# Order of loads and of the first ten group steps at the start of an eight-core transformer kernel

### What is the reference?

```python
mod = (silu(cond) @ w_ada + b_ada).reshape(9, 1024)      # w_ada is 1024 x 9216, f32
sh1, sc1, gt1, shm, scm, gtm, sh2, sc2, gt2 = mod
h = rmsnorm(x, norm_ffn1) * (1 + sc1) + sh1
x = x + 0.5 * gt1 * ((silu(h @ f1_gate) * (h @ f1_up)) @ f1_down)   # 1024 -> 2816 -> 1024
x = x + gtm * mixer(rmsnorm(x, norm_mix) * (1 + scm) + shm)
x = x + 0.5 * gt2 * swiglu(rmsnorm(x, norm_ffn2) * (1 + sc2) + sh2)
y = rmsnorm(x, norm_final)
```

### Which lines change?

All loads of the beginning are issued by GpSimd's queue, in one list: modulation pieces 2, 3, 0, 1, tile 1 of x, gate/up weights of groups 0 and 1, down weights of groups 0 and 1, piece 4, tile 2, piece 5, tiles 3 and 4, piece 6. SyncE loads only tile 0. Each tile from the list comes in two halves with a semaphore each. The first steps run as (0,0), (0,1), (1,0), (1,1), and from tile 2 on as before. For tiles 0 to 3 the down products of groups 0 and 1 are accumulated in one PSUM bank by four matmuls, and evicted once. The gate is scaled in two halves, after piece 4 and after piece 5. VectorE takes four of the eight squares of tile 1, and the first four products of tile 0 run before pieces 0 and 1 have landed. A fourth activation buffer (`actb`) is added, and piece 6 and those after it are multiplied from group 2 on.

```diff
@@ -159,8 +159,10 @@
         u_pj[key] = B.ring("pj", range(6), readers)
         plan.append(("pj",) + key)
 
-    def down(ph, g, t, dc):
+    def down(ph, g, t, dc, both=False):
         dn[ph, g, t, dc] = B.ring("dn", (4, 5, 6))
+        if both:
+            dn[ph, g - 1, t, dc] = dn[ph, g, t, dc]
         plan.append(("dn", ph, g, t, dc))
         if t == 4 and dc == 7 and g + 2 < NG:
             plan.append(("ld_d", ph, g + 2))
@@ -194,14 +196,15 @@
     stores["ks", 0, 4] = len(stores)
 
 
-    FIRST = [(g, t) for t in range(NT) for g in range(2)]
+    FIRST = ([(0, 0), (0, 1), (1, 0), (1, 1)] + [(g, t) for t in range(2, NT) for g in range(2)],
+             [(g, t) for t in range(NT) for g in range(2)])
     MIDDLE = [(g, t) for g in range(2, NG - 2) for t in range(NT)]
     LAST = ([(9, 0), (9, 1), (10, 0), (9, 2), (10, 1), (9, 3), (10, 2), (9, 4), (10, 3), (10, 4)],
             [(9, 0), (9, 1), (10, 0), (10, 1), (9, 2), (10, 2), (9, 3), (10, 3), (9, 4), (10, 4)])
 
-    SQ = {0: {(0, 1): (0, 2), (1, 1): (0, 3), (1, 2): (0, 4), (10, 1): (1, 0), (10, 2): (1, 1), (10, 3): (1, 2)},
+    SQ = {0: {(0, 2): (0, 3), (0, 3): (0, 4), (10, 1): (1, 0), (10, 2): (1, 1), (10, 3): (1, 2)},
           2: {(1, 0): (2, 2), (1, 1): (2, 3), (1, 2): (2, 4), (9, 2): (3, 0), (9, 3): (3, 1), (9, 4): (3, 2), (10, 4): (3, 3)}}
-    NM = {0: {(1, 1): (0, 2), (0, 2): (0, 3, 0), (1, 2): (0, 3, 4), (0, 3): (0, 4, 0), (1, 3): (0, 4, 4), (9, 3): (1, 0, 0), (10, 2): (1, 0, 4), (9, 4): (1, 1, 0),
+    NM = {0: {(1, 2): (0, 3), (1, 3): (0, 4), (9, 3): (1, 0, 0), (10, 2): (1, 0, 4), (9, 4): (1, 1, 0),
               (10, 3): (1, 1, 4), (10, 4): (1, 2)},
           2: {(0, 0): (2, 1), (0, 1): (2, 2, 0), (1, 1): (2, 2, 4), (0, 3): (2, 4, 0), (1, 3): (2, 4, 4), (10, 2): (3, 0, 0),
               (9, 3): (3, 0, 4), (10, 3): (3, 1, 0), (9, 4): (3, 1, 4), (10, 4): (3, 2)}}
@@ -211,20 +214,34 @@
 
 
         pend = []
-        order = FIRST + MIDDLE + LAST[ph // 2]
+        order = FIRST[ph // 2] + MIDDLE + LAST[ph // 2]
         for k, (g, t) in enumerate(order):
             fno[ph, g, t] = len(fsteps)
             fsteps.append((ph, g, t))
-            first = ph == 0 and g < 2 and t == 0
             sq, nm = SQ[ph].get((g, t)), NM[ph].get((g, t))
             soon = SQ[ph].get(order[k + 1]) if k + 1 < len(order) else None
-            todo = []
-            if not first:
+            early = ph == 0 and k < 10
+            if early:
+                todo = []
+                if (g, t) == (1, 4):
+                    todo = [(0, 4, dc) for dc in range(NCH)]
+                    pend = [(1, 4)]
+                if (g, t) == (1, 1):
+                    todo = [(1, 0, dc, True) for dc in range(4)]
+                if g == 0 and t > 2:
+                    todo = [(1, t - 1, dc, True) for dc in range(NCH)]
+                if (g, t) == (0, 2):
+                    for dc in range(4):
+                        down(0, 1, 1, dc, True)
+                        scale(0, 2, range(dc, dc + 1))
+                    ada(5)
+                    for dc in range(4, NCH):
+                        down(0, 1, 0, dc, True)
+                        scale(0, 2, range(dc, dc + 1))
+                    todo = [(1, 1, dc, True) for dc in range(4, NCH)]
+            else:
                 todo = [(*key, dc) for key in pend for dc in range(NCH)]
                 pend = []
-            if ph == 0 and (g, t) == (0, 1):
-                pend = [todo[8][:2]]
-                todo = todo[:8]
             if ph == 2 and (g, t) in ((0, 1), (0, 2)):
                 out_proj(t + 2, nm=(2, 3) if t == 2 else None)
             for q in range(4):
@@ -233,10 +250,13 @@
                 plan.append((what, ph, g, t, j))
                 if q == 3 and t == 4 and g + 2 < NG:
                     plan.append(("ld_gu", ph, g + 2))
-                if ph == 0 and (g, t, q) == (0, 1, 0):
-                    for piece in (4, 5):
-                        ada(piece)
-                if ph == 0 and g > 0 and q == 3 and (t == 1 or (t == 3 and g in (2, 4))):
+                if (ph, g, t, q) == (0, 1, 1, 1):
+                    squares(0, 2)
+                if (ph, g, t, q) == (0, 1, 1, 3):
+                    norm(0, 2)
+                if ph == 0 and (g, t, q) == (1, 0, 3):
+                    ada(4)
+                if ph == 0 and g > 1 and q == 3 and (t == 1 or (t == 3 and g in (2, 4, 6))):
                     ada(6 + len([1 for p in u_ada if p >= 6]))
                 if sq and sq not in ADDED and q < 2:
                     squares(*sq, range(4 * q, 4 * q + 4))
@@ -246,35 +266,39 @@
                     squares(*soon, range(2 * q - 2, 2 * q))
                 if sq and q == 3:
                     norm(*sq)
-                if (ph, g, t) == (0, 1, 0) and q == 1:
-                    norm(0, 1)
                 if nm and len(nm) == 3:
                     scale(*nm[:2], range(nm[2] + q, nm[2] + q + 1))
                 n = len(todo) // 4
-                for i, (g1, t1, dc) in enumerate(todo[n * q:n * q + n]):
-                    down(ph, g1, t1, dc)
+                for i, (g1, t1, dc, *both) in enumerate(todo[n * q:n * q + n]):
+                    down(ph, g1, t1, dc, *both)
                     if nm and len(nm) == 2 and i < 2:
                         scale(*nm, range(2 * q + i, 2 * q + i + 1))
-                if nm and not todo:
-                    scale(*nm, range(2 * q, 2 * q + 2))
-                if (ph, g, t) == (0, 1, 0) and q >= 2:
-                    scale(0, 1, range(4 * q - 8, 4 * q - 4))
-            if (ph, g, t) == (0, 0, 0):
-                squares(0, 1)
-            pend.append((g, t))
+                if nm and not todo and not (early and q == 3):
+                    scale(*nm, range(3 * q, min(3 * q + 3, NCH)) if early else range(2 * q, 2 * q + 2))
+                if (ph, g, t) == (0, 0, 0) and q < 2:
+                    scale(0, 1, range(4 * q, 4 * q + 4))
+            if not early:
+                pend.append((g, t))
         if ph == 0:
             squares(1, 3)
         for dc in range(NCH):
             down(ph, *pend[0], dc)
 
-    for piece in range(4):
+    for piece in (2, 3, 0, 1):
         plan.append(("ld_ada", piece))
-    plan += [("ld_gu", 0, 0), ("ld_gu", 0, 1), ("ld_d", 0, 0), ("ld_ada", 4), ("ld_ada", 5), ("ld_d", 0, 1), ("ld_ada", 6)]
+    plan += [("ld_x", 1), ("ld_gu", 0, 0), ("ld_gu", 0, 1), ("ld_d", 0, 0), ("ld_d", 0, 1), ("ld_ada", 4), ("ld_x", 2), ("ld_ada", 5),
+             ("ld_x", 3), ("ld_x", 4), ("ld_ada", 6)]
     squares(0, 0)
     norm(0, 0)
-    for piece in range(4):
+    for piece in (2, 3):
+        ada(piece)
+    plan.append(("early", 0, 0, range(4)))
+    for piece in (0, 1):
         ada(piece)
     scale(0, 0)
+    plan.append(("sqv", 0, 1, range(4)))
+    squares(0, 1, range(4, 8))
+    norm(0, 1)
     feed_forward(0)
     plan.append(("mixers",))
 
...
@@ -442,7 +467,7 @@
         condT = prm[:, 104:120].rearrange("p (k c) -> p c k", k=2)
 
         xT = put("xT", [128, NT, NCH, TILE], F32, R0)
-        actb = [put(f"actb{i}", [128, 2, 512], BF16, R0 + 81920 + 2048 * i) for i in range(3)]
+        actb = [put(f"actb{i}", [128, 2, 512], BF16, R0 + 81920 + 2048 * i)  for i in range(3)] + [put("actb3", [128, 2, 512], BF16, R0 + 118784)]
         sgb = [put(f"sgb{i}", [128, 512], F32, R0 + 88064 + 2048 * i) for i in range(2)]
         adas = [put(f"adas{i}", [128, 4096], BF16, R0 + 92160 + 8192 * i) for i in range(3)]
         ssum = put("ssum", [128, 512], F32, R0 + 116736)
...
@@ -616,18 +641,20 @@
                 elif what == "dn":
                     ph, g, t, dc = p[1:]
                     u = dn[ph, g, t, dc]
-                    wdv = ffn_w(g % 2)[2]
-                    k = fno[ph, g, t]
-                    if t == 0 and dc == 0:
-                        e.wait_ge(d_wd[g % 2], ffn_loads(ph, g))
-                    if dc == 0:
-                        u1 = gu[ph, g, t, 1, "up"]
-                        e.wait_ge(ps_free[u1.b], u1.done)
+                    groups = (0, 1) if (ph, g) == (0, 1) and t < 4 else (g,)
+                    for g1 in groups:
+                        if t == 0 and dc == 0:
+                            e.wait_ge(d_wd[g1 % 2], ffn_loads(ph, g1))
+                        if dc == 0:
+                            u1 = gu[ph, g1, t, 1, "up"]
+                            e.wait_ge(ps_free[u1.b], u1.done)
                     if u.need:
                         e.wait_ge(ps_free[u.b], u.need)
-                    for j in range(G):
-                        mm = e.matmul(banks[u.b], wdv[:, j, dc * 128:(dc + 1) * 128], actb[k % 3][:, j, :], start=(j == 0),
-                                      stop=(j == G - 1))
+                    for g1 in groups:
+                        wdv, act_in = ffn_w(g1 % 2)[2], actb[fno[ph, g1, t] % 4]
+                        for j in range(G):
+                            mm = e.matmul(banks[u.b], wdv[:, j, dc * 128:(dc + 1) * 128], act_in[:, j, :],
```

(60 more changed lines are left out.)

### What does the profiler show before the change?

The page is one execution under the profiler, slowest core; times in us unless marked ns, Lnnn a source line. Parts: engine busy times, 40 slices in busy tenths (PEclk is TensorE's granted clock), DMA queues, the critical chain, the costliest instruction groups (busy, mean ns, idle before and its releaser), DMA issues.

```text
span 1898.0 us, 30909 instructions; the slowest of 8 cores (1890.7 to 1898.0 us)
## 1 busy us (share of the span) xinstructions
PE 1792.7 (94%) x10123; PEld 814.6 (43%) x10123; DVE 1191.0 (63%) x1710; ACT 640.6 (34%) x943; POOL 252.1 (13%) x249
## 2 busy tenths in 40 slices
PE   2799999999999999998998999999999999999996
PEld 1334444444444344444343444444444444444442
DVE  1387666666666945666774334457776666666688
ACT  2562111111113655665885222245511111111144
POOL 1000000000002300215572000023100000000033
PEclk7899999999999999999999999999999999999998
DMA  9942333432211544431224112061031111111114
GB/s 181 227 103 50 63 56 57 78 56 52 38 34 45 150 109 92 88 85 49 79 68 106 34 34 34 30 170 45 1 67 27 30 28 18 34 34 34 34 46 177
DMA packets 21784, 130.28 MB, mean 69 GB/s; under 512 B 2560, under 2 KB 3968, under 8 KB 12672
## 3 DMA queue, kind: packets, MB, share of 16 engines
q0 software_dynamic: 12672, 74.63, 22.8%
q1 hardware_dynamic: 8960, 53.68, 8.0%
HBM read 178.67 MB, written 23.59 MB: 107 GB/s over the span
## 4 chain that ended last, share of the span: by engine, by line
PE 85%; DVE 4%; DMA 3%; issue 3%; ACT 3%; POOL 1%; another core or an unknown queue 0%; DVEq 0%; ACTq 0%; POOLq 0%; SPq 0%
PE ps L613 39%; PE ps L566 20%; PE ps L629 19%; PE ps L763 3%; PE ps L718 2%; DMA ada<-w_ada 2%; ACT sqb L891 1%; DVE tmpn L1056 1%; DMA nv_na<-vst 1%; DMA wslot<-f1w 1%; DVE xT L992 1%; DVE xT L963 1%; DVE osb L1065 1%; PE ps L599 1%; PE ps L583 1%
## 5 line engine op out<-in xcount | busy, mean ns | idle before, releaser
L613 PE MATMUL ps<-hT,wslot 128*128 128x512 bf16 x3520 | 838.1, 381 | 12.4 <-ACT hT L852 8.5
L992 DVE SCALAR_TENSOR_TENSOR xT<-ps,scal,xT 128x512 f32<-128x512 f32 x880 | 619.3, 744 | 184.4 <-PE ps L629 183.3
L613 PEld LDWEIGHTS ps<-hT,wslot 128*128 128x128 bf16 x3520 | 345.3, 98 | 435.6 <-issue 25.2
L629 PE MATMUL ps<-actb,wslot 128*128 128x512 bf16 x1760 | 456.3, 380 | 10.5 <-DVE xT L992 4.4
L862 ACT ACTIVATE sgb<-ps 128x512 f32<-128x512 f32 x220 | 131.2, 596 | 803.2 <-PE ps L613 802.9
L629 PEld LDWEIGHTS ps<-actb,wslot 128*128 128x128 bf16 x1760 | 169.0, 98 | 224.3 <-issue 29.7
L981 DVE TENSOR_TENSOR actb<-ps,sgb 128x512 bf16<-128x512 f32 x220 | 152.1, 691 | 166.6 <-PE ps L613 152.3
L566 PE MATMUL ps<-hT,w_g 128*128 128x512 bf16 x640 | 145.6, 381 | 0.0
L1077 DVE TENSOR_TENSOR tmpn<-ps,tmpn 128x512 f32<-128x512 f32 x80 | 55.3, 692 | 121.1 <-PE ps L566 121.1
L891 ACT ACTIVATE sqb<-ps 128x1024 bf16<-128x1024 f32 (+1 forms) x128 | 120.4, 1007 | 9.7 <-PE ps L718 9.7
L852 ACT ACTIVATE hT<-tmpn,scal 128x512 bf16<-128x512 f32 x120 | 83.7, 718 | 80.8 <-DVE tmpn L969 80.5
(11 more groups left out here) (102 smaller groups left out, 1167.2 us busy)
## 6 DMA issues: line engine op xcount, KB each, us to landing
adas<-w_ada POOLq DMA_DIRECT2D x17, 1024.0 KB, 10.3
wslot<-f1w POOLq DMA_DIRECT2D x11, 1024.0 KB, 8.8
wslot<-f2w POOLq DMA_DIRECT2D x11, 1024.0 KB, 8.0
xT<-x_fm SPq DMA_DIRECT2D x5, 2048.0 KB, 17.6
scrX<-xT SPq DMA_DIRECT2D x5, 2048.0 KB, 7.4
xT<-scrX SPq DMA_DIRECT2D x5, 2048.0 KB, 13.2
csT<-c_cs SPq DMA_DIRECT2D x16, 512.0 KB, 3.9
y_fm<-xT SPq DMA_DIRECT2D x8, 1024.0 KB, 4.0
```

What stands on the lines that cost most here:

```text
L613: mm = e.matmul(banks[u.b], wv[:, c, j * 128:(j + 1) * 128], hT[:, c, tsl(t)], start=(c == 0), stop=(c == 7))
L629: mm = e.matmul(banks[u.b], wdv[:, j, dc * 128:(dc + 1) * 128], actb[k % 3][:, j, :], start=(j == 0), stop=(j == G - 1))
L992: e.scalar_tensor_tensor(xT[:, HOME[t], dc, :], banks[u.b], scal[:, ph, 2, dc, kind(t):kind(t) + 1], xT[:, HOME[t], dc, :], ALU.mult, ALU. ...
```

### How fast was the old version?

| | |
|---|---|
| times of three runs | 1898.67, 1898.98, 2180.4 us |
| the profiled execution, its own time | 1899.57 us |
| span in its trace, slowest core | 1898.0 us |
| spans of the eight cores | 1890.7 to 1898.0 us |
| TensorE busy | 1792.7 us (94%) |
| VectorE busy | 1191.0 us (63%) |
| ScalarE busy | 640.6 us (34%) |
| chain that ended last: TensorE, DMA | 85%, 3% |

### Did it help?

The edit hardly moved the run time (-0.45%).

The changed kernel takes 0.9955 of the time before (95% interval 0.9937 to 0.9973), which is 8.5 us less than 1898.82 us, or 1890.3 us. Three of its six runs are 1889.27, 1889.91 and 1891.07 us; the other three were disturbed (the median of all six is 1923.42 us), as some runs of nearly every kernel here are, so every ratio goes by the undisturbed runs alone, while the time given with it in the experiments is the median of all runs of that kernel.

The account below looks back on a forecast made before the run. TensorE was taken as bound first by loads, then by VectorE. Start 52 + work 112 + losses 8 = 172 us for the stage, later stages unchanged, piece 6 taking back 1 us: 1890 us, range 1879 to 1899.

Parts of the forecast that it names:

- 52 us for the start: First gate matmul: tile 1 ahead of group 0's weights moves it back 7 us, from 44.80 to 52 us.
- 112 us of work: TensorE's large matmuls in the steps of groups 0 and 1, statistics and modulation pieces after the start: 112 us.
- 8 us of losses: In the first stage: 2 us slow clock, 5 us tile 2's evictions and scales crowding VectorE, 1 us other waits.
- the gain of the stage: Steps of groups 0 and 1 end at 172 us instead of near 182; gain 9 to 10 us.
- The later start: First gate matmul: tile 1 loaded ahead of group 0's weights moves it back by 7 us, to 52 us.
- The filled waits: Two tiles of group 0, then group 1, fill TensorE while down weights (65 us), piece 4 (71), tile 2 (78) arrive.
- The rival: One queue moves less than two: weights near 60 us, stage end about 188, 1905 us in all; no separate chance.
- The step that was off: Groups 0 and 1: 32 merged evictions save VectorE 24 us, most of it behind TensorE.
- this crowding: Tile 2's evictions and scales crowd VectorE in the first stage; 5 us kept for it.

### Why was the prediction right, and the step of it that was off?

The forecast was 1890 us within 1879 to 1899; measured 1890.3 us by the ratio. The main cause is that four gate and up steps, which need little of what is still missing, fill TensorE where it had waited for loads: between its first gate matmul and the first down product of group 2 its waits for loads fell from 11.3 to 0.7 us, and in all it loses 17.1 us less there to waiting and to the lower clock, against a start 6.3 us later. The evictions had to be merged for this to reach the end.

**The account.** Before, that stretch ran from 44.80 to 193.69 us on the slowest core, 148.9 us, and held 552 matmuls of 512 columns (1.73 us per 8) and three modulation pieces (0.8 us each), 121.6 us of work; so 27.3 us were lost. TensorE was idle for 18.0 us of them, and busy for 9.3 us beyond the work; the granted clock was 0.50 (1.2 GHz) from 70 to 80 us and 0.93 over the stretch. After, it ran from 51.14 to 180.36 us, 129.2 us, with 544 such matmuls by the program (the trace has 533 of them) and two pieces, 119.0 us of work; 10.2 us were lost, 7.1 us idle and 3.1 us beyond the work, at a granted clock of 0.98 over the stretch. The difference of 17.1 us, plus 2.6 us of work that lies elsewhere now, less the 6.3 us, is the 13.4 us by which the stage became shorter.

On the slowest cores 9.6 us of it are left at the end: from that point to the end it takes 1708.0 us after and 1704.3 us before. By the mean of the eight cores the account closes: the start is 5.0 us later, the stage 11.6 us shorter, and the spans 10.9 us shorter (1883.9 against 1894.7 us); the 0.7 us between fits piece 6 (0.8 us), which now lies behind this stage. So the slowest core of the trace after took 3.8 us more than the mean for the rest, and why was not followed.

**How the sum came out.** The forecast had the ten steps of groups 0 and 1 end at 172 us, by 52 us for the start, 112 us of work and 8 us of losses. With the 40 matmuls (8.6 us) that still lie between there and the first down product of group 2 that is 180.6 us, and 180.36 us was measured. This is in part luck, since three terms were off and nearly cancel: the start was 0.9 us early, the work was 110.4 us, 1.6 us less, and the losses were 10.2 us, 2.2 us more. For the gain of the stage 10 us were forecast, and 13.3 us were measured on the slowest cores, 11.6 us by the mean.

**The later start.** It was forecast at 52 us, since tile 1 was put ahead of the first weights; it was 51.14 us. With the loads put back as before and all else as changed, tile 1 came later, the start moved by a further 11.2 us, the first down product of group 2 by 11.6, and the kernel took 1901.18 us. So the start passes on one to one in the new order, while in the old one it did not: the kernel before with the new loads started 5 us later and lost only about 2 us (ratio 1.0012), as its waits behind the start became shorter.

**The filled waits.** The forecast was that two tiles of group 0 and then of group 1, ahead of the down products, would cover the transfers of the down weights, of modulation piece 4 and of tile 2. They did, and piece 5 was not waited for either: waits for loads in the stretch fell from 11.3 to 0.7 us. With the new loads and the old steps the wait for piece 5 stayed at 6.07 us. Which tile comes second does not matter: with those two steps exchanged the kernel took 0.9945 of the time before.

**One queue in place of two.** The rival was that one queue moves less than two, which would have put the first weights near 60 us. It did not come about: the first gate matmul started at 51.14 us. In the first 120 us the kernel before moved 24.3 MB, with the transfer engines full until about 117 us; the changed kernel moved 23.2 MB, all but 2.2 MB of it from GpSimd's queue, and they were full until about 110 us. That is 0.21 MB per us both times. The Trainium skill, "DMA: Bandwidth & Descriptors", section "Issuing engines are not separate DMA queues", says that transfers started from different engines run on the same 16 DMA engines and interleave. The trace agrees in that the rate stayed the same.

**The step that was off.** The forecast called the 24 us that the merged evictions save on VectorE "most of it behind TensorE" and gave them no price; the gain was to come from the order of loads and steps. With the evictions put back apart, and everything else as changed, the kernel took 1898.07 us (ratio 0.9994, 0.9983 to 1.0005), so that without them nothing clear of noise is left of the gain. Most of the 24 us is indeed hidden, but some 7.5 us of it reach the end, nearly as much as the whole gain. The new order puts the first products of both groups next to the scale products of tile 2. There VectorE has 16 operations of 0.75 us with merging, and 24 without; it was busy for 11.84 of 14.8 us with merging and for 18.41 of 21.5 us without, and TensorE's down products waited 7.9 us for it up to the first one of group 2, where they waited 1.1 us with merging. Another 3.6 us were lost in the later tiles. The forecast did hold 5 us for this crowding, but of merged evictions, and had no rival in which merging is what the gain depends on.

**What is shown and what is not.** Each of these kernels lacks a part of the change, and none gains: the new loads alone 1.0012, steps and merging with the old loads 1.0009, loads and steps without merging 0.9994, loads and merging with the old steps 1.0059, merging alone 1.0060. The new steps alone were not run. In the last two ScalarE's squares and scales were crowded by the way in which the merged products were placed (4.66 us of TensorE waiting in one place), so how much merging would bring in a better order of the old steps stays open, and with it how much of the gain is the order of the steps by itself. The smaller parts of the change, the gate in two halves, the first four products of tile 0 ahead of pieces 0 and 1, four squares on VectorE and the later piece 6, were not taken out one by one.

### What carries over to other kernels?

When a start is bound by a fixed stream of loads, list what each step needs and run first the steps that need the least of what is still missing; change the order of the loads and the order of the steps together, as the new loads with the old steps (1.0012) and the new steps with the old loads (1.0009) were each worth nothing here. Work that was waiting then falls together in a shorter time, so count what the other engines have to do per step of TensorE: here the evictions of the first two groups had to be halved, for four of the five tiles, for the gain to show. A product that is moved also moves its cover: a step of 32 matmuls and 7 us has no room for squares and scales that take ScalarE 9.7 us (two times 2.18 and four times 1.33 us), though the same step with 32 matmuls of down products in it had.

### What did the runs show of the hardware?

Two groups' products accumulated in one bank by four matmuls cost TensorE nothing over two banks with two each: eight of them took 1.72 us from start to start, as eight gate matmuls did, and four matmuls of a single group took 0.86 us (180.36 to 181.22 us); the eviction stayed at 744 ns. From TensorE's timeline of the changed kernel:

```profile
121.36 1.89 PE L656 MATMUL ps<-actb,wslot 128*128 128x512 bf16 x8
123.08 1.89 PE L638 MATMUL ps<-hT,wslot 128*128 128x512 bf16 x8
```

ScalarE's change of function table is a visible step on the chain behind each tile's statistics. From the changed kernel's chain of waits (start, us, what):

```profile
83.05 1.74 PE ps L624 x8
84.86 1.28 ACT L873
86.15 0.60 ACT rstd L873
...
86.84 0.64 ACT rstd L875
```

The unnamed row of 1.28 us is the table load ahead of the logarithm, twice as long as the operation that it is for. The Trainium skill, "ScalarE: Activation LUTs", section "What ACT_TABLE_LOAD costs", gives about 1283 ns for the load; the trace agrees. It adds about 1380 ns of DRAIN, which makes about 2.66 us for a switch of tables; here the logarithm starts 1.29 us after the load did (84.86 to 86.15 us), so this switch cost 1.29 us in all.
